# High weights times high and low tokens: two matmuls of 132 columns into one set of PSUM columns, in place of one of 264

**Profiler page.** The page is one execution under the profiler, slowest core; times in us unless marked ns, Lnnn a source line. Parts: engine busy times, 40 slices in busy tenths (PEclk is TensorE's granted clock), DMA queues, the critical chain, the costliest instruction groups (busy, mean ns, idle before and its releaser), DMA issues.

```text
span 320.8 us, 5602 instructions; the slowest of 8 cores (310.8 to 320.8 us)
## 1 busy us (share of the span) xinstructions
PE 273.0 (85%) x2033; PEld 248.5 (77%) x2033; DVE 241.5 (75%) x438; ACT 171.0 (53%) x337; POOL 138.7 (43%) x168
## 2 busy tenths in 40 slices
PE   7799799964019999899999919999999969999990
PEld 6799788842017898699659919999999959999980
DVE  0089999999985589975754726999977886875856
ACT  0247761031147996385573265698777655565612
POOL 0017899354332039430011216389999970010124
PEclk9999979978558999988888867888888877888997
DMA  7999999723143277199996999939999999960001
GB/s 150 282 326 305 328 318 318 247 68 75 56 131 114 83 197 199 18 264 320 228 21 70 340 308 327 336 118 290 301 297 299 297 310 343 330 235 0 2 0 67
DMA packets 23163, 66.72 MB, mean 208 GB/s; under 512 B 6328, under 2 KB 7864, under 8 KB 22752
## 3 DMA queue, kind: packets, MB, share of 16 engines
q1 hardware_dynamic: 23136, 66.36, 72.0%
HBM read 65.37 MB, written 0.99 MB: 207 GB/s over the span
## 4 chain that ended last, share of the span: by engine, by line
DVE 31%; PE 27%; POOL 14%; DMA 13%; ACT 5%; issue 4%; SPq 3%; DVEq 0%; ACTq 0%; POOLq 0%
DVE conv_sum L1251 19%; PE bank L511 12%; POOL hidden L1176 7%; DMA v_out_res<-v 6%; PE bank L515 6%; DMA v<-slabs_in 5%; DVE w_low L1210 4%; POOL carry L1183 3%; POOL hidden L1126 3%; DMA ring<-slabs_in 3%; SPq L337 2%; PE bank L621 2%; PE bank L431 1%; PE bank L463 1%; POOL kv_low L1094 1%
## 5 line engine op out<-in xcount | busy, mean ns | idle before, releaser
L856 ACT ACTIVATE w_high<-ring 128x1024 fp32r<-128x1024 f32 x74 | 76.0, 1051 | 19.8 <-PE bank L515 12.7
L1210 DVE SCALAR_TENSOR_TENSOR w_low<-ring,w_high 128x1024 f16<-128x1024 f32 x58 | 74.4, 1305 | 10.8 <-ACT w_high L856 10.8
L1251 DVE SCALAR_TENSOR_TENSOR conv_sum<-conv_in,par,conv_sum 128x162 f32<-128x162 f32 x99 | 62.7, 691 | 1.0
L1094 POOL TENSOR_TENSOR kv_low<-ring,w_high 128x1024 fp32r<-128x1024 f32 x16 | 41.4, 2595 | 22.9 <-ACT w_high L856 21.5
L511 PE MATMUL bank<-tokens_b,w_high 128*128 128x264 f32 x240 | 41.9, 319 | 1.4 <-DVE tokens_b L1412 1.4
L511 PE MATMUL bank<-hidden,w_high 128*128 128x264 f32 x256 | 40.5, 315 | 2.5 <-POOL hidden L1176 2.5
L511 PEld LDWEIGHTS bank<-hidden,w_high 128*128 128x128 f32 x256 | 36.8, 219 | 3.0 <-POOL hidden L1176 3.0
L511 PEld LDWEIGHTS bank<-tokens_b,w_high 128*128 128x128 f32 x240 | 35.3, 216 | 2.0 <-issue 1.8
L431 PE MATMUL bank<-x,ring 128*128 128x162 f32 (+1 forms) x192 | 31.7, 330 | 2.4 <-DMA ring<-slabs_in 2.2
L431 PEld LDWEIGHTS bank<-x,ring 128*128 128x128 f32 x192 | 30.1, 214 | 4.1 <-issue 1.6
L1176 POOL TENSOR_TENSOR hidden<-full_h,hidden 128x132 fp32r<-128x132 f32 x32 | 29.8, 931 | 5.9 <-ACT hidden L1049 5.9
(11 more groups left out here) (165 smaller groups left out, 519.7 us busy)
## 6 DMA issues: line engine op xcount, KB each, us to landing
ring<-slabs_in SPq DMA_DIRECT2D x91, 512.0 KB, 10.3
kT<-slabs_in SPq DMA_DIRECT2D x10, 512.0 KB, 8.3
v<-slabs_in SPq DMA_DIRECT2D x10, 512.0 KB, 9.3
late_slabs<-slabs_in SPq DMA_DIRECT2D x4, 512.0 KB, 13.6
mem<-memT_in SPq DMA_DIRECT2D x1, 1024.0 KB, 13.5
sample_k<-dec_k_in SPq DMA_DIRECT2D x1, 1024.0 KB, 6.9
sample_v<-dec_v_in SPq DMA_DIRECT2D x1, 1024.0 KB, 10.9
yT_res<-z SPq DMA_DIRECT2D x4, 132.0 KB, 1.8
```

What stands on the lines that cost most here:

```text
L856: act.activation(high_slot(n), slab_at(n), ACT.Copy, scale=1.0 if n in KV else UP).then_inc(sem("w_high_done"), 1)
L1094: pool.tensor_tensor(low_slot(n), slab_at(n), high_slot(n).bitcast(f32), ALU.subtract).then_inc(sem("kv_low_done"), 1)
L1210: stt(low_slot(n), slab_at(n), UP, high_slot(n).bitcast(f32), ALU.mult, ALU.subtract)\
L1251: ins = stt(conv[:, i], moved, weight, conv[:, i], ALU.mult, ALU.add)
```

**Old kernel.**

| what | value |
|---|---|
| median of 3 runs | 322.98 us (320.05 to 324.19) |
| the profiled execution, span of the slowest core (5) | 320.8 us |
| spans of the 8 cores | 310.8 to 320.8 us |
| TensorE matmul busy | 273.0 us (85%), 2033 instructions |
| TensorE weight load busy | 248.5 us (77%), 2033 instructions |
| DVE busy | 241.5 us (75%), 438 instructions |
| ACT busy | 171.0 us (53%), 337 instructions |
| GpSimd busy | 138.7 us (43%), 168 instructions |
| DMA | 66.72 MB, mean 208 GB/s |

**Reference program.**

```python
h = x @ w_in + b_in                      # then GLU, causal conv, group norm | trailing means
mix = concatenate([o_conv, o_pool]) @ w_out
x = layer_norm(DN_ALPHA * x + mix, ln1_g, ln1_b)
k, v = mem @ xk_w, mem @ xv_w            # 256 memory tokens
x = layer_norm(DN_ALPHA * x + (softmax((x @ xq_w) @ k.T * 256 ** -0.5) @ v) @ xo_w, ln2_g, ln2_b)
f = square(relu(x @ w1 + b1)) @ w2 + b2  # 1024 -> 4096 -> 1024
x = layer_norm(DN_ALPHA * x + f, ln3_g, ln3_b)
```

**Patch.** Each 264-column matmul becomes two of 132 with the same weights, both adding into PSUM columns 0 to 131; for K, one of 512 becomes two of 256. The joins after them go: one read of PSUM by ACT or DVE is left per block. The loads, the splits of weights and tokens and the order of blocks stay.

```diff
@@ -436,12 +436,10 @@ (TensorE, the K projection)
             for k in range(NB):
                 high, low = block_of(high_slot(n), k), block_of(low_slot(n), k)
-                both = memr[:, k].rearrange("p s n -> p (s n)")
-                if k == 0:
-                    pe.matmul(ps(name), high, both, start=True, stop=False)
-                pe.matmul(ps(name)[:, 0:NMEM], low, memr[:, k, 0], start=False, stop=False)
-                if k:
-                    ins = pe.matmul(ps(name), high, both, start=False, stop=k == NB - 1)
+                out = ps(name)[:, 0:NMEM]
+                pe.matmul(out, high, memr[:, k, 0], start=k == 0, stop=False)
+                pe.matmul(out, high, memr[:, k, 1], start=False, stop=False)
+                ins = pe.matmul(out, low, memr[:, k, 0], start=False, stop=k == NB - 1)
             end(name, ins)
...
         def high_product(name, n, t, k, start=False, stop=False):
 
-            return pe.matmul(ps(name)[:, 0:2 * T], block_of(high_slot(n), k % NB), t[0][:, k].rearrange("p s n -> p (s n)"),
-                             start=start, stop=stop)
+            high = block_of(high_slot(n), k % NB)
+            pe.matmul(ps(name)[:, 0:T], high, t[0][:, k, 0], start=start, stop=False)
+            return pe.matmul(ps(name)[:, 0:T], high, t[0][:, k, 1], start=False, stop=stop)
...
-        def k_low_part(j):
-            act.wait_ge(*filled(f"K{j}"))
-            if j >= 2:
-                act.wait_ge(sem("k_done"), j - 1)
-            act.activation(half[:, j % 2], ps(f"K{j}")[:, NMEM:2 * NMEM], ACT.Copy).then_inc(sem("k_low_part"), 1)
...
-        def query(j):
-            act.wait_ge(*filled(f"Q{j}"))
-            if j >= 2:
-                act.wait_ge(sem("q_done"), j - 1)
-            act.activation(half[:, j % 2, 0:T], by_high(f"Q{j}")[1], ACT.Copy, scale=SCALE * DOWN).then_inc(sem("q_low_part"), 1)
...
-            elif S_OF[f"H{j}"] in PLAIN:
-                act.activation(half[:, j % 2, 0:T], ps(f"H{j}")[:, 0:T], ACT.Identity, bias=col("b1", j)).then_inc(*read(f"H{j}"))
             else:
-                act.activation(half[:, j % 2, 0:T], by_high(f"H{j}")[1], ACT.Identity, scale=DOWN, bias=col("b1", j))\
-                    .then_inc(sem("h_low_part"), 1)
+                act.activation(half[:, j % 2, 0:T], ps(f"H{j}")[:, 0:T], ACT.Identity, scale=1.0 if S_OF[f"H{j}"] in PLAIN else DOWN,
+                               bias=col("b1", j)).then_inc(*read(f"H{j}"))
...
         def k_sum(j):
 
             name = f"K{j}"
-            dve.wait_ge(sem("k_low_part"), j + 1)
-            tt(kT[:, j], ps(name)[:, 0:NMEM], half[:, j % 2], ALU.add).then_inc(sem("k_done"), 1)
+            dve.wait_ge(*filled(name))
+            dve.tensor_copy(kT[:, j], ps(name)[:, 0:NMEM]).then_inc(sem("k_done"), 1)
...
             dve.wait_ge(*filled(f"{name}{j}"))
-            stt(z[:, j], high, DOWN, carry[:, j], ALU.mult, ALU.add).then_inc(sem("ln_part"), 1)
-            if after:
-                split_lows_after(after)
-            dve.wait_ge(sem("ln_part"), NB * (n - 1) + j + 1)
-            stt(z[:, j], low, DOWN, z[:, j], ALU.mult, ALU.add).then_inc(*read(f"{name}{j}"))
+            stt(z[:, j], ps(f"{name}{j}")[:, 0:T], DOWN, carry[:, j], ALU.mult, ALU.add).then_inc(*read(f"{name}{j}"))
...
-            if S_OF[name] not in PLAIN:
-                dve.wait_ge(sem("h_low_part"), H_SPLIT.index(j) + 1)
-                stt(part, by_high(name)[0], DOWN, part, ALU.mult, ALU.add).then_inc(*read(name))
```

More of the change, by code:

```diff
@@ L241, in ps @@
         return banks[:, BANK[name], :]
-    def by_high(name):
-        return ps(name)[:, 0:T], ps(name)[:, T:2 * T]
     def filled(name):
@@ L895, in _ @@
         for j in range(NB):
-            k_low_part(j)
             split_high()
@@ L997, in attended @@
             act.activation(tokens_r[0][:, 2 * h:2 * h + 2, 0, 0:TP], two, ACT.Copy).then_inc(sem("attended_high"), 1)
-        query(0)
-        query(1)
         split_highs_after("V1.3")
-        query(2)
         v_out_of(1, 0)
@@ L1005, in _ @@
         warm(ACT.Exp)
-        query(3)
-        query(4)
         split_highs_after("Q0")
         exponents(0)
-        query(6)
         exponents(1)
-        query(7)
         split_highs_after("Q2")
@@ L1336, in _, with ln_sum @@
             float16(tokens_16[0][:, i], conv[:, i, 0:T]).then_inc(sem("conv_16"), 1)
-        def ln_sum(n, name, j, after=None):
+        def ln_sum(n, name, j):
             if S_OF.get(f"{name}{j}") in PLAIN:
@@ L1342, in ln_sum @@
                 tt(z[:, j], ps(f"{name}{j}")[:, 0:T], carry[:, j], ALU.add).then_inc(*read(f"{name}{j}"))
-                dve.sem_inc(sem("ln_part"), 1)
                 return
-            high, low = by_high(f"{name}{j}")
             dve.wait_ge(*filled(f"{name}{j}"))
-            stt(z[:, j], high, DOWN, carry[:, j], ALU.mult, ALU.add).then_inc(sem("ln_part"), 1)
-            if after:
-                split_lows_after(after)
-            dve.wait_ge(sem("ln_part"), NB * (n - 1) + j + 1)
-            stt(z[:, j], low, DOWN, z[:, j], ALU.mult, ALU.add).then_inc(*read(f"{name}{j}"))
+            stt(z[:, j], ps(f"{name}{j}")[:, 0:T], DOWN, carry[:, j], ALU.mult, ALU.add).then_inc(*read(f"{name}{j}"))
         def ln_centred_sums(n, name, then=None):
@@ L1430, in query @@
             name = f"Q{j}"
[L1431 to L1436, removed]
+            dve.wait_ge(*filled(name))
+            ts(q[:, j], ps(name)[:, 0:T], SCALE * DOWN if j in Q_SPLIT else SCALE, None, ALU.mult).then_inc(sem("q_done"), 1)
             dve.wait_ge(sem("q_done"), j + 1)
@@ L1522, in _ @@
             tt(half[:, j, 0:T], half[:, j, 0:T], rstd[:], ALU.mult).then_inc(sem("early_scaled"), 1)
-        H_SPLIT = [j for j in range(FB) if S_OF[f"H{j}"] not in PLAIN]
         for j in range(FB):
             name, part = f"H{j}", half[:, j % 2, 0:T]
-            if S_OF[name] not in PLAIN:
-                dve.wait_ge(sem("h_low_part"), H_SPLIT.index(j) + 1)
-                stt(part, by_high(name)[0], DOWN, part, ALU.mult, ALU.add).then_inc(*read(name))
             split_lows_after(f"H{j - 1}" if j else "XO7")
```

**Outcome.** The edit cost 12.4% of the run time.

The changed kernel took 362.75 us (median of 6 runs, 359.84 to 363.58), the kernel before 321.78 us on the same chip (6 runs). The ratio is 1.124, with a 95% interval of 1.115 to 1.133: 41 us slower, where 67 were forecast. Times of one kernel fall in two groups some 10 us apart, because in some executions the cores of one die are granted a lower clock: times given here are medians of all executions, and ratios with an interval leave those executions out.

What follows compares the result with a forecast made beforehand. It took TensorE to set the pace, with narrow matmuls paced by weight loads: Y 29 us, H 21, the other 176 pairs 20, K 1 to 2, less perhaps 4, about +67 us: 390 us, range 368 to 412.

Steps and rivals of the forecast that it cites:

- a repeated load isn't skipped and comes out from under the stream: All 616 pairs: each added matmul loads its weights again, hidden under 264 streamed columns but not under 132; about 115 ns more.
- The price of a load: Each matmul of a pair: 125 to 140 ns for 128 weight columns, so a pair costs 250 to 280 ns.
- TensorE set the pace through both products: Both feed-forward products: TensorE sets the pace, so added matmuls count in full, H 21 us and Y 29 us.
- H already waits a little: First feed-forward product: TensorE already waits a little elsewhere; part of perhaps 4 us set against the added time.
- the shorter end: After the last matmul: the sums lose an operation; part of perhaps 4 us set against the added time.
- TensorE may get a higher clock: First feed-forward product, granted clock 0.80: a less dense TensorE may get more of it, taking 10 us off.
- the dropped joins are worth little: Each block: the removed ACT read of PSUM and one of two DVE adds lie mostly off TensorE's path.
- it could be far worse: Narrow matmuls run as plain float32, 2 records of 146 ns: a pair 580 ns, kernel past 550 us; chance 1 in 10.

**Why the prediction was wrong.**

**The measured outcome and its main cause.** The change made the kernel 12.4% slower, 362.75 us against 321.78, because each of 616 matmuls of 264 float32r columns became two of 132 that each load their 128 x 128 float32 weights anew. At a granted clock of 1.00 (the 2.4 GHz level) one matmul of 264 columns took 125 ns, and two of 132 took 224 ns. The weights pace them: with 200 streamed columns a narrow matmul still took 112 ns, and with 64 weight columns instead of 128 it took some 63 ns while its 132 streamed columns stayed, and the kernel fell to 330.0 us. That adds 61 us of TensorE work; 41 showed, because part of it filled time in which TensorE had waited for GpSimd and DVE, and because the norm ahead of the first feed-forward product was shorter than before.

**That a repeated load isn't skipped and comes out from under the stream: right.** This was forecast from 13 matmuls on one operand that had 13 loads. Every one of the 2713 matmuls of the changed kernel has its load.

**The price of a load: right at the clock it was read at, high at the other.** It was put at 125 to 140 ns, from the difference between a load of 128 columns and one of 16 read at a granted clock near 0.8. On a core at 0.81, a kernel with the two matmuls and every join kept started a narrow matmul every 133 ns. At 1.00, which every core of the changed kernel's trace was granted in both feed-forward products, it was 112 ns, so a pair cost 99 ns more, not 115: 616 pairs make 61 us, not 71. The Trainium skill, "TensorE: Matmul & The Clock Gate", section "LDWEIGHTS (loading the stationary operand)", has a load's time as its columns over 1.2, in ns; an estimate from that is 107 for 128 columns and 53 for 64. The trace comes near with 112 per matmul for 128 at a clock of 1.00, and is off with 133 at 0.81; with 64 it has 63. The Trainium skill, on the same page, section "Weight-path perf modes — Fast Weight Load (FWL) and DoubleRow", says that the faster load is on for 128 weights whose type is not FP32; here the float16 loads lasted 97 ns and the float32 ones 192, and the float16 matmuls of 132 columns kept a pace of 59 ns.

**That TensorE set the pace through both products, but for a few us: wrong, and this is the step that failed.** It rested on TensorE being busy for 57.18 of 60 us in the first feed-forward product, and on a chain of waits in the second that was nothing but its matmuls. For the first product it nearly held. For the second, the chain was read from 262.41 us on, while that product began at 252.9 us on that core (5); in the 9.5 us between, the chain ran through GpSimd's and DVE's work on the hidden tokens and DVE's splits:

```profile
251.54 1.37 POOL hidden L1126
253.00 0.48 DVE full_h L1539
...
258.12 1.09 DVE w_low L1210
259.44 2.72 DVE w_low L1210 x2
262.41 0.94 PE bank L515 x8
```

On core 3, TensorE was busy for 13.0 of the 20 us in which the second product began, mostly waiting for GpSimd's low parts of the hidden tokens, whose operations took 1.4 to 1.5 us beside DVE's splits and 0.43 alone, and its clock was 0.83 there. The prediction had "H already waits a little" and the shorter end together at 4 us. With DVE's splits made light, the kernel before took 304.2 us instead of 317.1 on one chip, its second product 47.7 us instead of 58.3 and its first 46.6 instead of 48.4. In the changed kernel the same edit left them at 72.9 and 64.8. So in the second product 25.3 us of added TensorE work (256 pairs at 99 ns) cost 14.6, because 10.6 went into waits that were there before and the lower clock behind them; in the first, 18.2 us of work cost 16.4.

Over the whole kernel, cores 3 lie 38.5 us apart where the pairs add 61. Of the 38.5, 2.4 came ahead of the pairs. Of the 25 us that did not show, 12.4 are those of the two products, and 6.7 are the norm ahead of the first one. The other 6 lie in the mix (3.6 of 6.3 showed) and from the queries to the attention output (8.1 of 11.1); their cause stays open. The latter stretch alone took 40.6 to 44.8 us on cores 0 to 3, 6 and 7 of the kernel before.

**That TensorE may get a higher clock, worth 10 us, left out of the sum: it got one, but not in the first product.** The 0.80 was read on core 5; on cores 0 to 3, 6 and 7 of the same execution that product ran at 1.00 before the change too. What rose was the clock in the norm ahead of it, from 0.70 to 1.00 on cores 3, with 16.3 us becoming 9.6, and at the start of the second product, from 0.83 to 1.00. At the latter the lowest stretch (0.66) came where TensorE had just been idle behind GpSimd, and it went when the low parts were made light. In the norm, TensorE also waited 4.7 us for squares before the change and 1.5 after it. Which of the two, the shorter wait or the higher clock, brought the other, and why the change brought either, was not tried.

**That the dropped joins are worth little: right.** With the two matmuls writing to columns of their own and every join kept, the kernel took 362.9 us, and stage by stage its matmuls took as long as the changed kernel's (29.5 us for the mix, 73.0 for the second product).

**That it could be far worse, as a plain float32 matmul: no.** A narrow float32r matmul is one record of 112 ns, not two of 146.

**What to carry to other kernels.**

When one wide matmul is cut into several on the same weights, compare each piece's streamed columns with the load of its weights, which is paid again every time: here pieces of 132 and of 200 columns cost the same 112 ns, pieces of 256 (those of K) 118, and one matmul of 264 columns 125. Before work added to an engine is counted in full, look, on a core at a granted clock of 1.00 and from the first operation of the stage on, for what that engine waits for; if the chain of waits runs through another engine, part of the added work is free there (here 10.6 of 25.3 us), and the same edit costs all of it once the other engine is made faster (25.2 us).

**What the runs showed of the hardware.**

- With 128 float32 weight columns, each loaded for one matmul, narrow float32r matmuls start every 112 ns at a granted clock of 1.00, whether 132 or 200 columns stream, and every 133 ns at 0.81 (132 columns). With 64 weight columns and 132 streamed it is about 63 ns.
- The same norm between two products took 7.6 to 10.4 us on cores granted 1.00 in it, and 15.8 on two cores granted 0.79, in one execution of one kernel.
- A GpSimd operation that starts beside a DVE split of 128 x 1024 float32 elements ends shortly behind it: one of 8 columns took 1.34 us and ended 0.26 us after the split, and operations of 132 columns took 0.43 us alone and 1.4 to 1.5 us beside a split. The Trainium skill, "GPSIMD Engine Reference", section "1. Specifications", has GpSimd's SBUF interfaces shared with VectorE, with contention from DVE instructions that read two SBUF inputs; the split reads two (the slab and its high part), and the trace agrees. So cutting a GpSimd operation's size need not shorten it; cutting the DVE operation did, and on core 3 the longest of the 32 operations that make the hidden low parts fell from 1.54 to 0.51 us.
